# Pairing the key and value products of sample attention in the MLP stage

## What was changed

From step 24 on, the key products of units t and t + 1 and then the value products of units t - 12 and t - 11 stand together at the head of every even step; odd steps have none. VectorE turns keys two units ahead instead of one, SyncE loads the keys four steps ahead instead of two and after the weight loads of its step, and ScalarE loads the value unit t - 10 in step t instead of t - 9. In the fourth step of a chunk, the first half of the MLP products no longer stands ahead of the value products.

```diff
+            def keys_at(t):
+                if t < MLP_AT - 1:
+                    return [t + 2]
+                return range(MLP_AT + 1, MLP_AT + 4) if t == MLP_AT - 1 else [t + 4] if t + 4 < KT_ALL else []
+
             for t in range(END + 1):
                 c, x = (t - MLP_AT) // 8, t % 8
-                if t + 2 < KT_ALL:
-                    if t % 2 == 0:
-                        k_ids = page_ids((t + 2) // UNITS, (t + 2) % UNITS)
-                    load_keys(t + 2, k_ids)
...
+                for n in keys_at(t):
+                    if n % 2 == 0:
+                        k_ids = page_ids(n // UNITS, n % UNITS)
+                    load_keys(n, k_ids)
...
             def values_ahead(t):
-                if t - LAG + 2 < KT_ALL:
-                    load_values(t - LAG + 2)
-
-            load_values(MLP_AT - LAG + 1)
+                if MLP_AT - LAG + 1 <= t - LAG + 1 < KT_ALL:
+                    load_values(t - LAG + 1)
+
...
+                if t == MLP_AT - 1:
+                    turn_unit(MLP_AT + 1)
...
-                    turn_unit(t + 1)
+                    turn_unit(t + 2)
...
-                if t < KT_ALL:
+                if t < MLP_AT:
                     score_keys(t)
+                elif t < KT_ALL and t % 2 == 0:
+                    score_keys(t)
+                    score_keys(t + 1)
...
-                if 0 <= t - LAG < KT_ALL:
-                    weigh_values(t - LAG)
+                if t < MLP_AT:
+                    if t >= LAG:
+                        weigh_values(t - LAG)
+                elif t % 2 == 0:
+                    for v in (t - LAG - 1, t - LAG):
+                        if MLP_AT - LAG <= v < KT_ALL:
+                            weigh_values(v)
...
-                if t % 8 == 3:
-                    mlp(t, 0)
-                    sample_weigh(t)
-                else:
-                    sample_weigh(t)
-                    mlp(t, 0)
+                sample_weigh(t)
+                mlp(t, 0)
```

## The program it belongs to

```python
past = cache_k[layer, page_table[:, :own * ppb]].astype(jnp.float32)
kmean = jnp.mean(past.reshape(DB, own, MOBA_BLOCK, N_HEADS, HEAD_DIM), axis=2).transpose(0, 2, 1, 3)
gate = jnp.einsum('bhtd,bhnd->bhtn', qh.astype(jnp.float32), kmean)
_, sel = lax.top_k(gate, n_sel)
...
x = x + g1 * (jnp.concatenate([attn, pool], axis=-1) @ w_out)
h = rms_norm(x, norm_mlp) * (1 + sc2) + sh2
return x + g2 * (jnp.square(jax.nn.relu(h @ w_up)) @ w_down)
```

## The kernel as it stood

| what | value |
|---|---|
| median of 3 runs | 942.89 us (942.82 to 944.96) |
| profiled execution, its own time | 941.84 us |
| its span | 940.0 us |
| TensorE busy (matmul) | 862.9 us, 92% |
| VectorE / ScalarE / GpSimd busy | 513.5 / 244.1 / 131.7 us |
| granted TensorE clock, mean | 0.961 of full speed |
| HBM read | 248.57 MB, 269 GB/s over the span |

### Its profile

The page is one execution under the profiler, slowest core; times in us unless marked ns, Lnnn a source line. Parts: engine busy times, 40 slices in busy tenths (PEclk is TensorE's granted clock), DMA queues, the critical chain, the costliest instruction groups (busy, mean ns, idle before and its releaser), DMA issues.

```text
span 940.0 us, 17120 instructions
## 1 busy us (share of the span) xinstructions
PE 862.9 (92%) x6765; PEld 614.4 (65%) x6765; DVE 513.5 (55%) x880; ACT 244.1 (26%) x427; POOL 131.7 (14%) x134
## 2 busy tenths in 40 slices
PE   4889999787799898699999999999999999998896
PEld 3467776455577576476777777777777667664576
DVE  4452322566676584756776776777765333421324
ACT  3140223455411132131141130220411404101202
POOL 0005800000000000021130130220310303100200
PEclk8699999999999899799999999999999999998999
DMA  9902235887779678789999998998987879799942
GB/s 300 378 3 91 90 120 211 315 313 268 245 253 345 197 258 307 266 286 314 299 341 317 333 337 298 355 330 292 374 271 246 279 255 316 244 341 376 401 160 96
DMA packets 133378, 254.26 MB, mean 270 GB/s; under 512 B 10646, under 2 KB 61579, under 8 KB 125099
## 3 DMA queue, kind: packets, MB, share of 16 engines
q1 hardware_dynamic: 81107, 168.86, 51.2%
q10 hardware_dynamic: 51424, 81.81, 25.4%
q0 software_dynamic: 768, 2.51, 0.7%
HBM read 248.57 MB, written 4.75 MB: 269 GB/s over the span
## 4 chain that ended last, share of the span: by engine, by line
PE 78%; DMA 11%; DVE 5%; ACTq 2%; ACT 2%; issue 1%; SPq 1%; DVEq 0%
PE PS L1580 76%; DMA VR<-in_w_ada_dram 4%; DMA VR<-in_cache_v_dram 3%; ACTq L883 2%; DMA VR<-in_w_up_dram 1%; DMA KR<-in_w_ada_dram 1%; DMA W<-in_w_up_dram 1%; PE PS L1897 1%; PE PS L1756 1%; DVE KT L1145 1%; DVE hT L1461 0%; PE PS L2176 0%; DVE tops L1241 0%; ACT W_split L846 0%; DVE sums L1016 0%
## 5 line engine op out<-in xcount | busy, mean ns | idle before, releaser
L1580 PE MATMUL PS<-H_split,W_split 128*128 128x512 f32 (+1 forms) x672 | 223.0, 395 | 2.0 <-DVE hT_split L1071 2.0
L1580 PE MATMUL PS<-gT_split,W_split 128*128 128x512 f32 (+1 forms) x576 | 172.0, 374 | 1.1 <-DVE xT L1442 1.1
L1145 DVE STREAM_TRANSPOSE KT<-KR 128x512 f32<-128x512 f32 x256 | 161.6, 681 | 10.7 <-DMA KR<-in_cache_k_dram 10.7
L1580 PEld LDWEIGHTS PS<-H_split,W_split 128*128 128x128 f32 x672 | 127.2, 193 | 50.8 <-issue 24.0
L1303 DVE TENSOR_TENSOR W_split<-W,W_split 128x1024 fp32r<-128x1024 f32 x64 | 87.0, 1363 | 85.7 <-ACT W_split L846 85.5
L1580 PEld LDWEIGHTS PS<-gT_split,W_split 128*128 128x128 f32 x576 | 104.5, 188 | 42.1 <-issue 18.0
L846 ACT ACTIVATE W_split<-W 128x1024 fp32r<-128x1024 f32 x64 | 67.4, 1054 | 247.7 <-issue 156.4
L1580 PE MATMUL PS<-hT_split,W_split 128*128 128x512 f32 (+1 forms) x336 | 130.2, 388 | 0.0
L1580 PE MATMUL PS<-kT_split,W_split 128*128 128x512 f32 (+1 forms) x288 | 105.6, 367 | 0.0
L1580 PE MATMUL PS<-KT,qcur 128*32 128x128 f32 (+1 forms) x2080 | 75.8, 288 | 8.3 <-DVE KT L1145 7.6
L1342 DVE SCALAR_TENSOR_TENSOR xT<-PS,mods,xT 128x512 f32<-128x512 f32 x56 | 41.5, 749 | 73.2 <-PE PS L1580 73.1
(11 more groups left out here) (274 smaller groups left out, 917.6 us busy)
## 6 DMA issues: line engine op xcount, KB each, us to landing
KR<-in_cache_k_dram SPq DMA_DIRECT2D x256, 256.0 KB, 4.7
VR<-in_cache_v_dram ACTq DMA_DIRECT2D x256, 256.0 KB, 5.6
W<-in_w_up_dram SPq DMA_DIRECT2D x32, 512.0 KB, 7.8
W<-in_w_down_dram SPq DMA_DIRECT2D x32, 512.0 KB, 7.5
VR<-in_w_ada_dram ACTq DMA_DIRECT2D x7, 1024.0 KB, 5.6
smp<-in_w_ada_dram ACTq DMA_DIRECT2D x7, 1024.0 KB, 5.1
W<-in_w_in_dram SPq DMA_DIRECT2D x3, 2048.0 KB, 9.0
VR<-in_w_up_dram SPq DMA_DIRECT2D x3, 2048.0 KB, 10.1
```

Source lines behind the costliest of these rows:

```text
L1145: dve.transpose(ktb[:, t % 2, s, :], kring[:, t % 2, s, :]).then_inc(kt_ev, 1)
L1580: return pe.matmul(out, lhsT, rhs, start=start, stop=stop, **kw)
```

## Forecast, written ahead of the run

The prediction took TensorE to bound the stretch where the change acts. Its terms, -8 + 17 + 3 = +12, taken as +9, gave 952 us, range 935 to 965; chances 0.27 faster, 0.08 within 0.3%, 0.65 slower.

## Measured

The kernel now needs 5.7% more time.

With the change the kernel takes 999.51 us (median of 4 runs, 993.93 to 1009.03) against 942.86 us in the same comparison: ratio 1.0573, 95% interval 1.0524 to 1.0621. An execution over 1.5% above the fastest of its kernel, here the one of 1009.03 us, is left out of a ratio. The profiled execution took 993.93 us with a span of 992.1 us, 52.1 us more than the span before.

A forecast was written before the change was run, and what follows sets the result against it.

The forecast's parts named there:

- the price of this lost slack, 17 us: Value loads: the odd unit, issued only in the odd step for the next, arrives late in six chunks, costing 17 us.
- The gain, 8 us by 28 changes of kind saved at 0.3 us each: TensorE's MLP stretch: pairing saves about 28 switches between MLP and key or value products, 0.3 us each, about 8 us.
- A wait of some 3 us in the fourth step's load, six times, 17 us: Fourth step of each chunk: odd unit wanted at about 558.3, there at about 561.5; some 3 us in six chunks.
- A landing of 5.6 us in the median: Odd value load: transfers land 2.9 to 8.7 us after issue, 5.6 in the median, the figure used for its arrival.
- The copy of the turned probabilities, 3 us: Odd step: no key product covers this copy any more, an estimated 0.5 us, six times, 3 us.
- The damping from +12 to +9: Final sum: lowered from +12 to +9 us because landings may be quicker when the queues hold less.

## Afterwards

### Why the prediction had the direction right and the size wrong

The main cause of the loss is shown: ScalarE issues the load of each odd value unit in the odd step, behind its own work, and TensorE wants the unit in the next step. TensorE's waits for values rose from 6.3 to 37.3 us. Issuing that load one step later in the kernel before, with no pairing at all, gave 996.74 us; issuing it from SyncE in the even step, with the pairs kept, gave 942.86 us, where the changed kernel takes 999.51 and the kernel before about 942.

The step that failed is the price of this lost slack, 17 us. The prediction priced one late load in each chunk of eight steps, that of the fourth step. It put the load of the second step and the clock behind a wait at nothing, and they were the larger part: some 24 us of waits and an estimated 17 us of lower clock.

Point by point:

- *The gain, 8 us by 28 changes of kind saved at 0.3 us each.* Right for one pair: two steps with one merged block take 14.75 us where they took 15.09, so 0.34 us a pair. The 8 us as a whole were not measured by themselves.
- *A wait of some 3 us in the fourth step's load, six times, 17 us.* The mechanism was right, but the place was too narrow. (The prediction's own figures, wanted at 558.3 and there at 561.5, make 3.2 us, or 19 for six.) That load cost less than forecast: six waits of 0.98 to 3.06 us, 10.8 us together. The odd unit's load issued in the second step, which also stands behind a relu and which the prediction didn't price, cost more: seven waits of 0.89 to 5.87 us, 24.2 us together. In one chunk the relu started at 616.70, the four issues ran from 616.83 to 619.86, and the last transfer landed at 630.94, with TensorE idle for 5.87 us.
- *A landing of 5.6 us in the median.* By it the second step's load looks harmless: issued at 619.22, it would have landed at 624.8, before the even unit's products end at 625.1. The last transfer took 11.72 us, while key and weight loads ran beside it and the transfers moved 418 GB/s. This wait was set by the last of four transfers in a crowded stretch, not by the median of all.
- *What follows a wait.* Not priced at all. After the 5.87 us wait the granted clock was 0.50 for about five microseconds. TensorE's busy time rose by 9.3 us although the pairs should have saved some 8 us, so by estimate about 17 us went to a lower clock. Two other figures agree: from 420 to 740 us the mean granted clock was 0.95 where it had been 1.00, which is some 16 us of 320; and with the load late and no pairs, so with nothing saved, the busy time rose by 19.7 us.
- *The copy of the turned probabilities, 3 us.* Right: with the VectorE copies counted in, these waits rose by 2.3 us.
- *The keys.* Missed: the waits for turned keys rose from 7.6 to 17.8 us. The second unit of the first pair was waited for 6.31 us and that of the second pair 1.13. Another 3.66 us came at 356.21, ahead of the pairs. SyncE now issues the key loads behind the weight loads of a step: between 328 us and the weight loads near 342 it issued four of them, where it had issued eight before, and VectorE waited 8.98 us for keys just ahead of that wait. With the key part of the change alone the kernel took 950.27 us, a ratio of 1.0065.
- *The damping from +12 to +9, "as landings may be quicker when the queues hold less".* Wrong way: the median landing of values between 420 and 740 us went from 5.8 to 6.1 us, the longest from 10.6 to 11.7.

Some of these waits in TensorE's timeline of the changed kernel: two for keys, then one for values loaded in the second step, one in the fourth, and again one of each:

```profile
356.21 1.30 PE L1586 MATMUL PS<-KT,qcur 128*32 128x128 f32 x32 [3.66 <-DVE KT L1149]
398.00 1.93 PE L1586 MATMUL PS<-KT,qcur 128*32 128x128 f32 x32 [6.31 <-DVE KT L1149]
...
486.41 1.82 PE L1586 MATMUL PS<-VR,smp 128*32 128x512 f32 x8 [4.20 <-DMA VR<-in_cache_v_dram]
508.61 1.10 PE L1586 MATMUL PS<-VR,smp 128*32 128x512 f32 x8 [2.08 <-DMA VR<-in_cache_v_dram]
...
704.69 1.65 PE L1586 MATMUL PS<-VR,smp 128*32 128x512 f32 x8 [4.00 <-DMA VR<-in_cache_v_dram]
...
727.88 1.09 PE L1586 MATMUL PS<-VR,smp 128*32 128x512 f32 x8 [3.06 <-DMA VR<-in_cache_v_dram]
```

The sum: 31.0 for values, 10.2 for keys, 2.3 for probabilities, about 17 for the clock, less 8 saved, makes 52.5; the span grew by 52.1 us. It is not a test of the 17 and the 8, as only their difference, 9.3 us, was measured in this kernel.

That moving both loads early isn't enough by itself was seen when ScalarE issued both in the even step ahead of its weight copies: the waits for values fell to 8.6 us, VectorE's waits for the copies between 420 and 740 us rose from 23.2 to 59.7, and the kernel still took 991.86 us.

### What to carry to other kernels

When a buffer is to be refilled later or used sooner, follow the issue, not only the transfer: list what stands before it in its engine's program in every kind of step, and price the last landing of a crowded stretch rather than the median. A load that must be early belongs in the program of an engine that is free then; put first on a busy engine, it only moves the wait to whoever needs that engine's other work. Before merging blocks for a third of a microsecond each, count the slack in steps that the merge takes away, and what a wait costs after it ends.

### What the runs showed of the hardware

The clock's answer to waits wasn't the same each time. TensorE's granted clock was 0.50 behind the wait of 5.87 us. It was 0.50 also in the 1.86 us of value products behind a wait of only 1.10 us, and 0.62 on average in the 1.9 us after them; behind a wait of 2.08 us it stayed at 1.00. Ahead of these two waits TensorE did the same work: the key products of a pair, a group of small sums and the value products of one unit. The two waits in the changed kernel, and the windows behind them (granted clock in the third column from the right):

```profile
435.54 1.94 PE L1586 MATMUL PS<-VR,smp 128*32 128x512 f32 x8 [1.10 <-DMA VR<-in_cache_v_dram]
...
508.61 1.10 PE L1586 MATMUL PS<-VR,smp 128*32 128x512 f32 x8 [2.08 <-DMA VR<-in_cache_v_dram]
```

```profile
435.54:437.40 1.86, 1.86 (x8) 0.21 (x8) 0.00 (x0) 0.00 (x0) 0.00 (x0) 0.50 0.35 94
437.40:439.30 1.90, 1.90 (x9) 1.54 (x6) 0.00 (x0) 0.00 (x0) 0.00 (x0) 0.62 1.13 372
...
508.60:512.00 3.40, 3.39 (x18) 2.21 (x19) 0.00 (x0) 0.00 (x0) 0.00 (x0) 1.00 0.99 293
```

So the length of the wait alone doesn't tell what it costs afterwards.

Issuing took its time here: four transfers of 256 KB took 2.9 to 3.0 us of ScalarE's program, half of the 5.6 us in which one lands in the median. With both loads first in ScalarE's even step the kernel took 991.86 us, with the odd one on SyncE in the same step 942.86. The Trainium skill, "DMA: Bandwidth & Descriptors", section "Issuing engines are not separate DMA queues", says that issuing from several engines saves only the time of the initiation, which is "usually small relative to the DMA itself". This case agrees for a single transfer: from 420 to 740 us the median landing of values was 5.6 us with two issuing engines and 5.8 with one, before the change, and one issue took 0.61 us. What mattered was the work that stood behind the issues in ScalarE's program, and the work that they stood behind.
